# Score matmuls of a gated recurrence, split into two of 64 keys each

### What is the reference?

```python
def step(S, inp):
    qc, kc, vc, gc = inp
    b = jnp.cumsum(gc, axis=2)
    diff = b[:, :, :, None, :] - b[:, :, None, :, :]
    decay = jnp.exp(jnp.where(causal[:, :, None], diff, -jnp.inf))
    scores = jnp.einsum('bhtsk,bhsk->bhts', qc[:, :, :, None, :] * decay, kc)
    o = (jnp.einsum('bhts,bhsv->bhtv', scores, vc)
         + jnp.einsum('bhtk,bhkv->bhtv', qc * jnp.exp(b), S))
    b_last = b[:, :, -1:, :]
    S = (S * jnp.exp(b_last[:, :, 0, :, None])
         + jnp.einsum('bhsk,bhsv->bhkv', kc * jnp.exp(b_last - b), vc))
    return S, o
```

### Which lines change?

Each score matmul of 128 stationary keys becomes two of 64 keys, one writing partitions 0 to 63 of the result and one partitions 64 to 127. Operands, results and order are otherwise the same.

```diff
+        KEY_HALVES = [slice(0, P // 2), slice(P // 2, P)]
...
             for c in range(UNIT):
                 cc = slice(half * HALF + c * P, half * HALF + (c + 1) * P)
-                nc.tensor.matmul(bank(0)[:, c * P:(c + 1) * P], bk[:, par, cc], bq[:, par, cc],
-                                 start=True, stop=True)
+                for rows in KEY_HALVES:
+                    nc.tensor.matmul(bank(0)[rows, c * P:(c + 1) * P],
+                                     bk[:, par, cc.start + rows.start:cc.start + rows.stop], bq[:, par, cc],
+                                     start=True, stop=True)
             for l, h in enumerate(LEVELS):
                 for c in range(UNIT):
                     keys = bk[:, par, half * HALF + c * P:half * HALF + (c + 1) * P] if h == 1 else \
                         kd[h][:, c * P:(c + 1) * P]
                     a = (l % 2) * 2 * P + c * (P // 2)
-                    last = nc.tensor.matmul(bank(1 + l // 2)[:, a:a + P // 2], keys,
-                                            right(qd[h][:, c * P:(c + 1) * P], h), start=True, stop=True)
+                    for rows in KEY_HALVES:
+                        last = nc.tensor.matmul(bank(1 + l // 2)[rows, a:a + P // 2], keys[:, rows],
+                                                right(qd[h][:, c * P:(c + 1) * P], h), start=True, stop=True)
             last.then_inc(scored.sem, 1)
```

### Where does the old version spend its time?

The page is one execution under the profiler, slowest core; times in us unless marked ns, Lnnn a source line. Parts: engine busy times, 40 slices in busy tenths (PEclk is TensorE's granted clock), DMA queues, the critical chain, the costliest instruction groups (busy, mean ns, idle before and its releaser), DMA issues.

```text
span 1487.8 us, 19810 instructions
## 1 busy us (share of the span) xinstructions
PE 1424.9 (96%) x8220; PEld 1215.2 (82%) x8220; DVE 739.1 (50%) x1178; ACT 440.2 (30%) x770; POOL 20.5 (1%) x48
## 2 busy tenths in 40 slices
PE   5999999999899999769999999999999999999998
PEld 5898989899667777559997888888888888888886
DVE  5466666753676565832362344352524335252437
ACT  6323232221566455930252111120111111111113
POOL 3000000000000000010000000000000000000000
PEclk8999999999999999999999999999999999999999
DMA  5211111011001000031111020110202011020202
GB/s 186 57 29 29 29 29 29 29 29 29 1 29 29 2 29 1 29 126 59 58 43 57 29 85 29 57 57 28 85 0 85 28 56 56 28 85 0 85 0 113
DMA packets 61190, 68.71 MB, mean 46 GB/s; under 512 B 1584, under 2 KB 54832, under 8 KB 61120
## 3 DMA queue, kind: packets, MB, share of 16 engines
q1 hardware_dynamic: 59408, 61.94, 13.1%
q0 software_dynamic: 1712, 5.78, 1.1%
HBM read 63.51 MB, written 4.19 MB: 46 GB/s over the span
## 4 chain that ended last, share of the span: by engine, by line
PE 92%; ACT 4%; DVE 2%; issue 1%; DMA 1%; POOL 0%; ACTq 0%; DVEq 0%; POOLq 0%
PE ps L267 18%; PE ps L268 18%; PE ps L269 18%; PE ps L1538 16%; PE ps L545 3%; PE ps L932 3%; PE ps L913 2%; PE ps L279 2%; PE ps L281 2%; PE ps L280 2%; PE ps L897 2%; PE ps L383 1%; DMA h_res<-in_x_dram 1%; ACT bv L502 1%; PE ps L967 1%
## 5 line engine op out<-in xcount | busy, mean ns | idle before, releaser
L267 PE MATMUL ps<-a_hi,w_hi 128*128 128x512 f32 (+2 forms) x960 | 356.6, 371 | 8.5 <-DVE a_lo L375 2.9
L268 PE MATMUL ps<-a_lo,w_hi 128*128 128x512 f32 (+2 forms) x960 | 349.5, 364 | 0.0
L269 PE MATMUL ps<-a_hi,w_lo 128*128 128x512 f32 (+2 forms) x960 | 349.2, 364 | 0.0
L267 PEld LDWEIGHTS ps<-a_hi,w_hi 128*128 128x128 f32 x960 | 181.6, 189 | 33.3 <-DVE a_lo L375 3.3
L269 PEld LDWEIGHTS ps<-a_hi,w_lo 128*128 128x128 f32 x960 | 181.1, 189 | 23.2
L268 PEld LDWEIGHTS ps<-a_lo,w_hi 128*128 128x128 f32 x960 | 181.6, 189 | 22.0
L1382 DVE TENSOR_TENSOR silu<-silu,ps 128x512 f32<-128x512 f32 x44 | 30.2, 687 | 320.1 <-ACT silu L1268 320.1
L1394 DVE TENSOR_TENSOR h_res<-h_res,ps 128x512 f32<-128x512 f32 x176 | 116.0, 684 | 47.9 <-PE ps L1538 47.7
L1268 ACT ACTIVATE silu<-ps 128x512 f32<-128x512 f32 x44 | 26.3, 597 | 338.4 <-PE ps L269 338.4
L267 PE MATMUL ps<-a_hi,d_hi 128*128 128x512 f32 x320 | 124.5, 389 | 0.0
L268 PE MATMUL ps<-a_lo,d_hi 128*128 128x512 f32 x320 | 124.5, 389 | 0.0
(11 more groups left out here) (193 smaller groups left out, 2009.3 us busy)
## 6 DMA issues: line engine op xcount, KB each, us to landing
w_raw<-in_w_in_dram SPq DMA_DIRECT2D x24, 512.0 KB
w_raw<-in_w_gate_dram SPq DMA_DIRECT2D x11, 1024.0 KB, 5.3
w_raw<-in_w_up_dram SPq DMA_DIRECT2D x11, 1024.0 KB, 5.4
w_raw<-in_w_down_dram SPq DMA_DIRECT2D x11, 1024.0 KB, 4.9
mixed<-in_x_dram SPq DMA_DIRECT2D x8, 512.0 KB, 7.3
w_raw<-in_w_out_dram SPq DMA_DIRECT2D x4, 1024.0 KB
h_res<-in_x_dram POOLq DMA_DIRECT2D x8, 512.0 KB, 8.0
out_dram<-h_sq SPq DMA_DIRECT2D x8, 512.0 KB, 2.6
```

Of the source, the lines that this page charges most:

```text
L267: nc.tensor.matmul(psum, wh, ah, start=k == 0, stop=False)
L268: nc.tensor.matmul(psum, wh, al, start=False, stop=False)
L269: last = nc.tensor.matmul(psum, wl, ah, start=False, stop=k == KT - 1)
```

### What were the times without the change?

| | before |
|---|---|
| median of 3 runs | 1490.07 us (1488.98 to 1490.54) |
| profiled execution, its own time | 1489.79 us |
| span of its trace | 1487.8 us |
| mean granted TensorE clock, as a share of full speed | 0.99 |
| TensorE matmul (PE) busy | 1424.9 us (96%), 8220 instructions |
| TensorE weight load (PEld) busy | 1215.2 us (82%), 8220 instructions |
| VectorE (DVE) busy | 739.1 us (50%) |
| ScalarE (ACT) busy | 440.2 us (30%) |
| chain that ended last: PE | 92% |
| score matmuls of the levels (L545): records | 448, from 84.4 to 340.3 us |

### What happened to the run time?

Faster: a run takes 1.5% less time than it did.

The median fell from 1489.89 us to 1466.86 us (five runs each; 1466.07 to 1468.82 with the change). The ratio is 0.9845, 95% interval 0.9832 to 0.9859: 23.0 us less.

What follows compares the result with a forecast made beforehand. The prediction took TensorE to bound the recurrence, with score matmuls paced by weight loads. Eight units at 56.7 us would stay about the same, with 1 us of gain: 1489 us, range 1465 to 1498 us.

Steps and rivals of the forecast that it cites:

- TensorE bounds the recurrence: Between 80 and 345 us TensorE waits only 3.5 us for another engine, so score gains or losses reach the end.
- the load, not the stream, set the pace of the old matmuls: Score matmuls: 111 ns a record for 128 or 64 streamed columns, so the load of 128 stationary columns sets the pace.
- If the loads stay one behind the other: Likeliest case for the scores: half the columns for twice the records, 7.1 us a unit as before; 1489 us.
- The 1 us of gain: Gain given to the likeliest case, in which a unit's scores take as long as before; 1489 us.
- the reading of the attention's value matmuls: Their two alternating 64-column tiles gave about 54 ns per further record, used for the split scores; possibly a stream bound.
- The rival that the prediction named: Score loads of the two halves run side by side: 27 ns a record, up to 28 us less; most of faster's 0.40.
- The way to slower: Short score streams do not hide the turn between halves: 64 ns for each of 1,024 records, 9 us more, 1499 us.
- the three chances: Whole kernel: faster by over 0.2% 0.40, within 0.2% 0.35, slower by over 0.2% 0.25.

### Why was the prediction right and where it failed?

The main cause of the 23.0 us: two matmuls of 64 stationary columns that alternate between the halves of the array run side by side, with their weight loads. The level matmuls stream only 64 columns, so the load of 128 stationary columns set their pace, 111 ns a record, the same as for the diagonals with 128 streamed columns. Cut in two, a record takes 29.2 ns, two take 58 ns, and the levels fall from 6.20 to 3.27 us in each of eight units. With the same matmuls ordered one half after the other a record took 57 ns, and the kernel took 1493.5 us, 0.4% longer than before the change.

- That TensorE bounds the recurrence, so that any gain in the scores reaches the end, was right. TensorE's waits for other engines in the recurrence stayed at 3.5 us, VectorE's 19.0 us of waiting for scores vanished with no effect of its own, and the scores give 22.4 us: 7.09 us a unit before, 4.29 us after, eight units.
- That the load, not the stream, set the pace of the old matmuls was right. With the halves in sequence a record took 57 ns both for 64 and for 32 streamed columns, half of the old 111 ns for half the columns.
- The step that failed was "If the loads stay one behind the other, a unit takes 128 x 54 ns + 0.16 us = 7.1 us", taken as the likeliest case at 1489 us. Loads of different halves do not stay one behind the other. A unit's scores took 1.02 + 3.27 = 4.29 us. The 1 us of gain in the 1489 us came from no row either; that sum alone gives 0.1 us.
- It failed in the reading of the attention's value matmuls, which already alternate two halves at about 54 ns a record. Two bounds fit that figure: a load of 64 columns, and half of a stream of 128 columns. The prediction named both, and took the first. The runs put a stream of 128 columns on one half at 110 ns, so 54 ns is two such streams side by side; the changed kernel's 128 column diagonals run at the same pace.
- The rival that the prediction named, 27 ns a record and 1462 us, is what happened, with two smaller terms. The levels came at 29.2 ns rather than 27, 896 x 2.2 ns = 2.0 us; and the diagonals, which stream 128 columns, could not halve at all: 64 ns a record, 128 x 37 ns = 4.7 us. At 27 ns for all 1,024 records 29.1 us would go (the prediction has 28 us, about half of 56.7 us); less these 6.7 us that is the 22.4 us of the scores.
- A term that the prediction put at nothing is the change of the stationary width: the first matmul of the projection after a unit's scores took 0.14 us longer than before, 1.1 us in eight units.
- The way to slower, 64 ns for every record, was right for the diagonals only (1.02 us for 16). With only the diagonals split the kernel took 1490.2 us, 1.5 us more than the kernel before.

The range of 1465 to 1498 us held the time, near its lower end, and faster had the largest of the three chances; the single time given, 1489 us, was that of the wrong case. That the range held is in part luck: the 1462 us of the rival that came true lie outside it, and only the smaller terms that the prediction did not have brought the time back in. The page on tiling of the Trainium skill ("TensorEngine Tiling (Array Packing)", Key Properties) states that "Different tiles can execute LdWeights and Matmul in parallel". This trace agrees: 29.2 ns in alternation against 57 ns in sequence.

The trace after ends 23.5 us earlier, and not all of that is the change. At the end of the last unit's scores it is 21.4 us ahead (319.16 against 340.55 us), which fits 22.4 us less the changes of width. The attention's value matmuls start 21.2 us ahead (359.9 against 381.1 us) and end 23.6 us ahead (their last starts at 621.6 against 645.2 us). Between those points the trace before has two stretches of 3.5 us, at 443.7 and at 631.4 us, with a granted TensorE clock of 0.51, the lower of its two levels (1.2 GHz); the trace after has 1.00 from 359.9 to 621.6 us. The lead grows at these two stretches and stays the same in between: from 21.2 to 22.8 us across the first, and to 23.6 us across the second. TensorE had been busy for 94% of the time from 381.1 us to the first, and for 93% from the first to the second. So about 2.4 us of the difference of these two executions came with the clock; no run shows whether the change has a part in when it falls.

### What carries over to other kernels?

The float32 matmuls of this kernel that stream fewer columns (64) than they hold stationary (128) were paced by the weight load; cutting the stationary tile into halves that alternate on different columns of the array nearly doubled their rate (6.20 to 3.27 us a unit). The order is what pays: the same halves one after the other gained nothing, and the matmuls that stream 128 columns gained nothing either. When an existing group of the kernel is used as a yardstick, look for a second bound that gives the same figure before the figure is put on another shape.

### What did the runs show of the hardware that was not expected?

- With each score matmul cut into four of 32 keys (1475.6 us for the kernel) the level records ran 14.6 ns apart, 208 on end, so TensorE can start matmuls that close. The Trainium skill ("TensorE: Matmul & The Clock Gate", Part 1) puts the least distance of two starts at about 25 ns; here the measurement differs, for matmuls on four different parts of the columns.
- With the same four parts TensorE idled for 0.2 to 1.3 us in each of the eight units (6.9 us in all), after about 100 to 210 level records and with nothing in the profile that it waited for; each time it went on 1.2 to 1.6 us after a 16 KB transfer on the queue for instructions had ended. The kernel with two parts shows no such gap: its 112 level records of a unit start at most 59 ns apart.
- With all of one half ordered ahead of all of the other (1493.5 us for the kernel) the matmuls of two different groups overlapped where they lay on different halves: the last diagonals on one half, 110 ns apart, let two level matmuls on the other half through in each interval. The first of these level matmuls started at 84.43 us, before three diagonals (84.53 to 84.75 us) that stand ahead of it in the program.
- Going from matmuls of 64 stationary columns back to 128 cost 0.14 us on the chain in each unit (0.36 us for the first projection record in place of 0.22).
